# Decoder block: weight loads queued behind the convolution's copies, own buffers for shift blocks, squares and scaling moved between engines

## The diff under test

The shift blocks of w_ada get buffers that the scale blocks don't use (four in the region of the third x block and of the copies, four in the first scale buffers), and the first four are loaded right behind the scale blocks; their eight products stand together. The small product that makes the scale column goes from VectorE to ScalarE. All eight squares of x block 1 are ScalarE's (two were VectorE's), four of block 2 are VectorE's (two before), and all of h of blocks 2 and 3 is ScalarE's (two of eight were GpSimd's). Which engine copies which accumulator out, and the order of h of block 1, change a little. `load_xsh(0)` is called earlier. The weight slots A, B and SWO are loaded only when the copy that was issued last has landed. One empty step is put before the layer norm of the last block. A function `warm` (matmuls on constants, to fill TensorE) is defined and never called.

```diff
-        wada = [f32ap(M + O_WADA + k * 4096, 1024) for k in range(KD)]
+        O_WSC = [M + O_WADA + k * 4096 for k in range(KD)]
+        O_WSH = [O_X + k * 4096 for k in range(4)] + O_WSC[0:4]
+        wada = [f32ap(x, 1024) for x in O_WSH + O_WSC]
+        B_wada = [xbuf("wada%d" % n, x, 4096) for n, x in enumerate(O_WSH + O_WSC)]
+        wada_sem = [dsem("d_wada%d" % n) for n in range(2 * KD)]
...
-            i = n % KD
+            i = n
             return sch.dma("sp", wada_sem[i], lambda e: e.dma_start(out=wada[i], in_=wada_d[:, n * 1024:(n + 1) * 1024]), writes=[B_wada[i]])
 
         def crit_scale(k):
-            STT(wada[k], wada[k], 1.0, cact, ALU.mult, ALU.mult, [B_wada[k], B_cact], [B_wada[k], B_sc[k]], accum_out=mod[:, 8 + k:9 + k])
-            STT(gm[:, k:k + 1], mod[:, 8 + k:9 + k], vecs[:, C_G1 + k:C_G1 + k + 1], bp1[:, k:k + 1], ALU.mult, ALU.add,
-                [B_sc[k], B_bp1, B_vec], [B_gmc[k]])
+            n = KD + k
+            STT(wada[n], wada[n], 1.0, cact, ALU.mult, ALU.mult, [B_wada[n], B_cact], [B_wada[n], B_sc[k]], accum_out=mod[:, 8 + k:9 + k])
+            ACT(gm[:, k:k + 1], mod[:, 8 + k:9 + k], AF.Identity, [B_sc[k], B_bp1, B_vec], [B_gmc[k]],
+                bias=bp1[:, k:k + 1], scale=vecs[:, C_G1 + k:C_G1 + k + 1])
...
-            tok_sh = [None] * KD
+            tok_sh = [crit_load(k) for k in range(4)]
...
-            in_sq(1, dve=(5, 7))
+            def warm(n):
+                sch.pe_group([lambda e: e.matmul(bank[0][:, 0:416], lhsT=ones_d, rhs=cst, start=True, stop=True) for _ in range(n)],
+                             reads=[B_cst], writes=[B_bank[0]])
+
+            in_sq(1)
             in_red(1, 7)
...
                 crit_scale(k)
-                tok_sh[k] = crit_load(k)
+                if k < 4:
+                    tok_sh.append(crit_load(4 + k))
...
-                if n % 4 == 1:
+                if n in (1, 3, 9, 11):
...
             crit_shift(0)
-            crit_shift(1)
             for r in range(2):
                 for blk in range(4):
                     raw_out(blk // 2, r, blk % 2, r * 4 + blk)
             sch.wait_tok("pool", tok_sh[3])
             tok_e = load_half(2, 0)
             load_half(2, 1)
-            crit_shift(2)
-            crit_shift(3)
+            for k in range(1, KD):
+                crit_shift(k)
             u_raw(2, 0)
-            crit_shift(4)
             u_raw(3, 0)
             for k in range(4):
                 in_h(0, k, "act")
-            crit_shift(5)
             u_raw(2, 1)
-            in_h(0, 4, "act")
-            in_h(0, 5, "act")
-            crit_shift(6)
-            in_h(0, 6, "act")
+            for k in range(4, KD):
+                in_h(0, k, "act")
             u_raw(3, 1)
-            crit_shift(7)
             m8 = mod[:, 0:KD]
             mrep = bass.AP(m8.tensor, m8.offset, [list(m8.ap[0]), [1, KD], [0, 32]])
             sch.op("dve", lambda e: e.tensor_copy(out=shb.rearrange("p (k c) -> p k c", c=32), in_=mrep), reads=list(B_sh), writes=[B_shb])
             shift_rows()
-            in_h(0, 7, "act")
-            for k in range(KD):
-                in_h(1, k, ("act", "dve", "act", "act", "dve", "act", "dve", "act")[k])
+            for k, eng in ((4, "act"), (5, "dve"), (6, "act"), (7, "dve"), (0, "act"), (1, "dve"), (2, "act"), (3, "act")):
+                in_h(1, k, eng)
...
                 for k in ks:
                     in_tmp(r, k)
-                    in_h(r, k, "pool" if k in (1, 4) else "act")
+                    in_h(r, k, "act")
 
             sc_unit(0, 0, (shift_cols, None))
             glu_raw(0, 0)
             sc_unit(0, 1)
-            in_sq(2, dve=(3, 7))
+            in_sq(2, dve=(1, 3, 5, 7))
             glu_raw(1, 0)
 
             def hook2():
...
             sc_unit(1, 0, (None, hook2))
             glu_raw(2, 0)
             glu_raw(3, 0)
+            load_xsh(0)
             sc_unit(1, 1)
             glu_raw(0, 1)
-            load_xsh(0)
             in_sq(3, dve=(1, 3, 5, 7))
             u_unit(0, 2)
             build_stap()
...
             u_unit(3, 2)
             for j in range(1, 4):
                 glu_raw(j, 1)
-            conv_a(0)
+            tok_xsh = conv_a(0)
             conv_b(0)
             for j in range(4):
                 u_unit(j, 3)
                 if j > 0:
                     step()
                 if j == 1:
+                    sch.wait_tok("pool", tok_xsh)
                     load_slot("A", w8_d[4])
-            load_slot("B", w8_d[5])
             sc_unit(0, 2)
             sc_unit(0, 3)
             flush()
-            conv_a(1)
+            tok_xsh = conv_a(1)
+            sch.wait_tok("pool", tok_xsh)
+            load_slot("B", w8_d[5])
             conv_b(1)
             sc_unit(1, 2)
             sc_unit(1, 3)
             sc_unit(2, 0)
             flush()
-            conv_a(2)
+            tok_xsh = conv_a(2)
+            sch.wait_tok("pool", tok_xsh)
+            load_slot("SWO", w4_d[1])
             conv_b(2)
-            load_slot("SWO", w4_d[1])
             for r in range(1, NR):
                 sc_unit(2, r)
             flush()
             load_slot("CWO", w4_d[0])
             conv_a(3)
+            pend.append(lambda: None)
             conv_b(3)
```

More of the change, by code:

```diff
@@ L253, in build_nc @@
         O_WADA, O_RS1, O_SMALL = 64768, 101632, 111872
-        wada = [f32ap(M + O_WADA + k * 4096, 1024) for k in range(KD)]
-        B_wada = [mbuf("wada%d" % k, O_WADA + k * 4096, 4096) for k in range(KD)]
-        wada_sem = [dsem("d_wada%d" % k) for k in range(KD)]
+        O_WSC = [M + O_WADA + k * 4096 for k in range(KD)]
[3 more added lines that the diff above has]
+        wada_sem = [dsem("d_wada%d" % n) for n in range(2 * KD)]
         cact = f32ap(O_CBF, 1024); B_cact = xbuf("cact", O_CBF, 4096)
```

## What the kernel has to compute

```python
c_act = silu(c)
sh1, sc1, gt1, sh2, sc2, gt2 = split(c_act @ w_ada + b_ada, 6)
h = rmsnorm(x, norm1_g) * (1 + sc1) + sh1                 # (S, D)
conf_in, sc_in, gate_in = split(h @ w_in)
u_a, u_b = split(conf_in + b_glu, 2)
u = u_a * sigmoid(u_b)
u = causal_dwconv(u, conf_dw_w) + conf_dw_b               # width 31, 512 channels
u = silu(layernorm(u, conf_ln_g, conf_ln_b))
y_a = u @ conf_w_out + conf_b_out
g_b, g_c, v = split(sc_in, 3)
y_b = (g_b * causal_dwconv(g_c * v, sc_dw_w)) @ sc_w_out  # width 3
ga, gb = split(sigmoid(gate_in + b_gate), 2)
x = x + gt1 * ((ga * y_a + gb * y_b) @ w_o)
h2 = rmsnorm(x, norm2_g) * (1 + sc2) + sh2
f_g, f_u = split(h2 @ w_gu, 2)
x = x + gt2 * ((silu(f_g) * f_u) @ w_down)
return rmsnorm(x, final_g)
```

## Baseline

| | us |
|---|---|
| median of 3 runs | 939.98 |
| lowest and highest run | 938.95 and 940.19 |
| the profiled execution | 938.87 |
| span of its slowest core | 937.3 |
| TensorE busy | 879.1 (94%) |
| VectorE busy | 472.9 (50%) |
| ScalarE busy | 320.5 (34%) |
| GpSimd busy | 38.1 (4%) |

### Profiler output for the unedited kernel

The page is one execution under the profiler, slowest core; times in us unless marked ns, Lnnn a source line. Parts: engine busy times, 40 slices in busy tenths (PEclk is TensorE's granted clock), DMA queues, the critical chain, the costliest instruction groups (busy, mean ns, idle before and its releaser), DMA issues.

```text
span 937.3 us, 13142 instructions; the slowest of 8 cores (932.0 to 937.3 us)
## 1 busy us (share of the span) xinstructions
PE 879.1 (94%) x4487; PEld 403.9 (43%) x4487; DVE 472.9 (50%) x749; ACT 320.5 (34%) x484; POOL 38.1 (4%) x62
## 2 busy tenths in 40 slices
PE   3699898598999999999999999999999999999996
PEld 0244343243444444444444444444444444444455
DVE  1866845545666565665853122283223532214678
ACT  3466684455532222225762111101111011112333
POOL 0001110000000000000001000000000000000000
PEclk9699999899999999999999999999999999999998
DMA  8995454740447655449005320141122212101225
GB/s 226 280 236 165 93 113 108 142 92 24 110 137 203 209 151 122 127 106 229 1 0 96 74 34 17 29 91 35 34 45 38 53 34 35 17 18 34 79 102 180
DMA packets 29155, 91.93 MB, mean 98 GB/s; under 512 B 3233, under 2 KB 13729, under 8 KB 24866
## 3 DMA queue, kind: packets, MB, share of 16 engines
q1 hardware_dynamic: 23618, 59.26, 20.6%
q0 software_dynamic: 5184, 31.57, 19.5%
q10 hardware_dynamic: 288, 0.26, 0.1%
HBM read 105.73 MB, written 8.39 MB: 122 GB/s over the span
## 4 chain that ended last, share of the span: by engine, by line
PE 83%; DMA 5%; DVE 5%; ACT 3%; SPq 2%; issue 2%; DVEq 0%; ACTq 0%
PE ps L361 62%; PE ps L1092 16%; DMA arena<-arena 3%; DVE arena L343 3%; ACT arena L340 2%; SPq L411 2%; PE ps L771 2%; DMA arena<-xc 1%; PE ps L647 1%; PE ps L450 1%; DVE arena L347 1%; ACT L340 1%; PE ps L557 1%; DVE arena L350 1%; DMA outT<-arena 0%
## 5 line engine op out<-in xcount | busy, mean ns | idle before, releaser
L361 PE MATMUL ps<-arena 128*128 128x512 bf16 (+1 forms) x3028 | 663.3, 381 | 9.1 <-ACT arena L340 3.1
L361 PEld LDWEIGHTS ps<-arena 128*128 128x128 bf16 (+1 forms) x3028 | 296.4, 98 | 370.2 <-issue 17.8
L343 DVE TENSOR_TENSOR arena<-ps,arena 128x512 bf16<-128x512 f32 (+2 forms) x158 | 108.2, 685 | 310.6 <-PE ps L361 228.7
L340 ACT ACTIVATE arena<-arena 128x512 bf16<-128x512 f32 (+2 forms) x221 | 144.2, 681 | 150.4 <-DVE arena L347 84.6
L340 ACT ACTIVATE arena<-ps 128x512 f32<-128x512 f32 x122 | 71.7, 594 | 304.8 <-PE ps L361 302.1
L347 DVE SCALAR_TENSOR_TENSOR arena<-ps,arena 128x512 f32<-128x512 f32 (+2 forms) x176 | 127.3, 726 | 68.0 <-PE ps L1092 41.5
L1092 PE MATMUL ps<-arena 128*128 128x512 bf16 (+1 forms) x800 | 154.0, 353 | 0.0
L343 DVE TENSOR_TENSOR arena<-arena 128x512 f32<-128x512 f32 (+5 forms) x211 | 126.4, 622 | 49.6 <-ACT arena L340 35.2
L340 ACT ACTIVATE arena<-ps,arena 128x512 f32<-128x512 f32 (+1 forms) x117 | 77.2, 685 | 136.8 <-PE ps L361 108.5
L1092 PEld LDWEIGHTS ps<-arena 128*128 128x128 bf16 x800 | 78.3, 98 | 74.2
L347 DVE SCALAR_TENSOR_TENSOR arena<-arena 128x512 f32<-128x512 f32 (+4 forms) x91 | 59.5, 662 | 22.2 <-ACT arena L340 17.1
(11 more groups left out here) (26 smaller groups left out, 43.3 us busy)
## 6 DMA issues: line engine op xcount, KB each, us to landing
arena<-wada SPq DMA_DIRECT2D x48, 512.0 KB, 7.2
arena<-w POOLq DMA_DIRECT2D x21, 1024.0 KB, 10.5
arena<-arena SPq DMA_DIRECT2D x64, 130.0 KB, 2.9
arena<-xc SPq DMA_DIRECT2D x8, 1024.0 KB, 8.7
arena<-xc SPq DMA_DIRECT2D x4, 2048.0 KB, 17.1
arena<-wd POOLq DMA_DIRECT2D x8, 768.0 KB, 6.8
outT<-arena SPq DMA_DIRECT2D x24, 256.0 KB, 2.3
arena<-w POOLq DMA_DIRECT2D x6, 512.0 KB, 11.9
```

Of the source, the lines that this page charges most:

```text
L340: sch.op("act", lambda e: e.activation(out=out, in_=in_, func=func, **kw), reads=reads, writes=writes)
L343: sch.op(eng, lambda e: e.tensor_tensor(out=out, in0=in0, in1=in1, op=op), reads=reads, writes=writes)
L361: fns.append(lambda e, lt=lt, rh=rh, i=i: e.matmul(bank[b], lhsT=lt, rhs=rh, start=(i == 0), stop=(i == n - 1)))
```

## On the chip

Faster: a run takes 1.8% less time than it did.

| | before | after |
|---|---|---|
| median, us | 940.09 | 923.02 |
| undisturbed executions, us | 938.95 to 941.64 | 922.99 to 923.67 |
| the profiled execution, us | 938.87 | 923.02 |
| spans of the eight cores, us | 932.0 to 937.3 | 918.5 to 921.5 |

The ratio of after to before is 0.982, with a 95% interval from 0.980 to 0.9839: 17.1 us between the medians.

What follows compares the result with a forecast made beforehand. TensorE was taken to bound the kernel, its matmuls almost gapless behind the last convolution. Savings of 13.8 + 4.0 + 2.6 + 1 - 1 = 20.4 us gave 920 us, range 914 to 928 us.

Steps and rivals of the forecast that it cites:

- both waits: TensorE's waits of 3.62 and 10.15 us for copies before the convolutions of blocks 1 and 2: claimed gone, 13.8 us.
- The feared outcome: Held loads queue up, GpSimd's small clears are held back, short convolution or gates wait for weights: near 945 us; slower 0.02.
- the slower matmuls behind the waits: Convolutions of blocks 1 and 2, 8.54 and 9.70 us against block 3's 7.11: claimed to give back 1.4 and 2.6 us.
- The empty step before the last layer norm: Claimed to take away most of TensorE's 2.60 us wait for VectorE's sums; counted as 2.6 us.
- the front: Reduction of block 1, waiting until 28.41 for VectorE's squares: two more squares on ScalarE release it some 1 us earlier.
- The wait of 2.98 us at 95.56: Added VectorE squares of block 2 and ScalarE tiles of h lie on the way to it; it may grow by 1 us.

## Review

### Why the prediction was right, and where its sum was off

**The main cause.** TensorE had stood still for the copies that spread u over the partitions, 3.62 us before the convolution of block 1 and 10.15 us before that of block 2, and the copies were late because weight loads were in flight with them. Holding three of those loads until the copies had landed, and nothing else (a fourth, behind them in the same queue, started later with them), took the kernel from 940.69 to 927.20 us, 13.5 of the 17.1 us that the whole change brought; all of the change without the holds took 936.82 us. Before the change, the 16 copies for block 1 took 11.5 us each at the median from issue to landing while two weight loads were under way; after it, with the loads held, 2.8 us. The two views of the transfers of the slowest core, 113 to 150 us, of before

```profile
arena<-arena SPq DMA_DIRECT2D x16, 130.0 KB, 11.5
arena<-w POOLq DMA_DIRECT2D x2, 1024.0 KB, 11.6
```

and of after (KB each, median us to landing):

```profile
arena<-arena SPq DMA_DIRECT2D x16, 130.0 KB, 2.8
arena<-w POOLq DMA_DIRECT2D x1, 1024.0 KB, 8.3
```

The longer wait, before block 2, doesn't show in a median: the copies for block 2 took 2.9 us at the median before the change, because most had landed when the two loads were issued at 166.38 and 167.40 us. Only the last copies were caught, and the convolution waits for all. The chain of work that ended last, of before, shows the last ones for block 1 and for block 2 (start us, us from there to landing):

```profile
135.03 14.15 DMA arena<-arena
...
167.64 16.73 DMA arena<-arena
```

That the two queues share transfer engines is what the Trainium skill states in "DMA: Bandwidth & Descriptors" ("Issuing engines are not separate DMA queues"): transfers started by different engines run on the same 16 DMA engines and interleave. This case's trace agrees, with 11.5 against 2.8 us for the same copies.

**Right: both waits go, and nothing new waits for weights.** The prediction took 13.8 us for the two waits from the slowest core; as a mean over the eight cores the two waits were 12.1 us, and after the change no core has them. The feared outcome, weights that come too late because each load queues behind the copies, did not occur: after the change no core's TensorE waits for a weight load from the first held one on, up to the end. (Four cores wait 0.4 to 1.7 us for weights at about 79 us, ahead of any held load; one core did before, 0.4 us.)

**Right in kind, partly given back: the slower matmuls behind the waits.** The prediction took back 4.0 us for the two convolutions that ran 8.54 and 9.70 us on the slowest core instead of 7.11; as a mean over the cores it was 2.8 us. After the change both take 7.11 us on every core. But the convolution of block 0, 7.11 us on the slowest core before, takes 8.79 us on three of the eight cores after (on one before), behind waits of about 2.0 us for its copies. That this comes from the change isn't shown: in the three other runs with held loads it is none, one and none of the eight cores.

**Wrong: "The empty step before the last layer norm takes away most of the 2.60 us".** An empty step is a blank place in the list of layer-norm pieces that are done between other matmuls, so that TensorE asks later for VectorE's sums; it was to be worth 2.6 us. Without that step the changed kernel took 924.01 us, ratio 0.9829 to before against 0.982 with it, no difference that can be told. On the slowest core the single wait of 2.60 us became three of 0.74, 0.29 and 1.76 us; as means over the cores the waits behind the last convolution are 2.62 us with the step and 2.56 us without it. The step changed where TensorE waits and not how long: the first gates, which use what the layer norm makes, waited instead.

**Missed: the stall had hidden VectorE's lateness.** While TensorE stood 10 us before the convolution of block 2, ScalarE and VectorE could catch up (from 170 to 184.5 us VectorE was busy for 9.46 of 14.50 us). With the stall gone, TensorE waits about 2.6 us (2.59 on the slowest core) for VectorE's sums soon after that convolution, on every core. It does so with the holds alone as well, so it is not owed to the moved squares. Putting an empty step there too brought the last convolution forward by 2.3 us and left the time at 923.80 us: the wait came back after it as 1.21 and 1.80 us. This wait and the step that gave nothing are 2.6 us each, 5.2 us of the sum that did not come.

**Mis-sized the other way: the front.** It was forecast at plus 1 us, for squares of x block 1 moved to ScalarE, and minus 1 us, for work added on the way to h of block 2. Over the cores, the reduction of x block 1 started 1.8 us earlier (27.81 to 25.97 us), now released by ScalarE's squares instead of VectorE's, and the front kept 2.1 us of gain up to the first convolution. The front is what made it: up to there the three other runs with the changed front gained 1.2, 1.9 and 2.1 us, and the one with the holds alone nothing. The wait of 2.98 us at 95.56 for h of block 2 did not grow (2.70 us); the slowest core has a new wait of 1.56 us for VectorE before the reduction of block 2, which would be the cost of VectorE's added squares. All of the change but the held loads is worth 3.9 us by the time. Which part of the front made its gain was not tried by itself.

So the predicted 920 us lay 3 us under the measured 923.02 us: 20.4 us forecast, less 5.2 us for the step that gave nothing and the wait that came out, plus some 2 us at the front, is 17.2 us, beside the 17.1 us that were measured. That they meet so closely is partly luck, for the two waits and the slower matmuls in that sum are one core's. The means over the eight cores close too, at a smaller gain: 2.1 us at the front, 12.1 us for the waits and 2.8 us for the slower matmuls, less 2.6 us for the new wait and 0.8 us for matmuls that ran slower elsewhere, are the 13.6 us gained up to the last convolution, and 14.2 us up to the end.

### What to carry to other kernels

A bulk load that isn't needed soon can be held behind a small transfer that is: look at the time from issue to landing of the small one with and without the load (of the last piece, if it comes in pieces: a median can hide it), and check that the held load still lands before its first use. A wait on a transfer also gives the other engines time to catch up; before its length is written down as gain, look at what those engines owe at that point. Asking later for a late result moved the wait in both places where it was tried here; look for slack further on before you count it as a gain.

### What the hardware showed that was not expected

The granted clock after the same short wait differs between cores. Windows of TensorE after the change, from the wait of about 2.6 us to the last convolution, on core 1 and on core 2 (length, busy us, granted clock, DMA share, GB/s):

```profile
180.11:194.84 14.73, 14.73 (x62) 0.88 0.77 158
...
181.97:195.01 13.04, 13.04 (x61) 1.00 0.65 134
```

The same matmuls took 14.73 us at a granted clock of 0.88 of 2.4 GHz, which mixes its two levels of 1.2 and 2.4 GHz, and 13.04 us at the full 2.4 GHz, behind waits of 2.57 and 2.59 us. The convolution of block 0 shows the same on cores 0 and 3: 8.79 us behind a wait of 1.99 us, 7.10 us behind one of 1.90 us. A wait of that size can cost some 1.7 us more than its own length, or nothing, and one trace of one core doesn't tell which.
